# Running sums of a state-space mixer turned and spread by 32-row products, with two gate products set between its states

## The edit

The running sums of a tile are now made once with heads on partitions: `da` is first copied into `spread`, where each of four quarters of 32 columns holds four heads, and one product with the upper triangle gives `acumT`. VectorE multiplies that by a small diagonal pattern (`diag4`) into `rows4`, where a row is zero except in its own head's block. A product of ones over 32 rows of it then spreads four heads' sums over all partitions; four such products, one for each quarter of the rows, give the four exponent tiles of a token tile, and the mask is added by one product of 512 columns a tile. The second token tile's exponents come ahead of all four `ydiag` products instead of between them. `gate4` and `gate5` move from ahead of the scan's transposes to between `state1` and `yoff0`, on TensorE and on ScalarE. A filler product near the end of the front part names its bank by the list.

```diff
--- before.py
+++ after.py
@@ -95,12 +95,12 @@
     + [(f"latT{n}", "dve") for n in range(4)]
     + [(f"qup{n}", "act") for n in range(6)]
     + [(f"kvup{n}", "act") for n in range(8)]
-    + [(f"gate{n}", "act") for n in range(6)]
+    + [(f"gate{n}", "act") for n in range(4)]
     + [(f"xsT{n}", "act") for n in range(4)]
-    + [("btok", "dve"), ("cb", "dve"), ("acum", "dve")]
-    + [(x, "act" if x[0] == "a" else "dve") for x in
-       ("acumb0 acumb1 acumb2 acumb3 state0 state1 yoff0 yoff1 ydiag0 acumb4 acumb5 ydiag1 acumb6 acumb7 "
-        "ydiag2 ydiag3".split())]
+    + [("btok", "dve"), ("cb", "dve"), ("acum", "dve"), ("acumT0", "dve"), ("acumT1", "dve")]
+    + [(x, "act" if x[0] in "ag" else "dve") for x in
+       ("acumb0 acumb1 acumb2 acumb3 state0 state1 gate4 gate5 yoff0 yoff1 acumb4 acumb5 acumb6 acumb7 "
+        "ydiag0 ydiag1 ydiag2 ydiag3".split())]
     + [(f"qT{n}", "act") for n in range(6)]
     + [(f"kT{n}", "act") for n in range(6)]
     + [("gate6", "act"), ("gate7", "act")]
@@ -163,6 +163,8 @@
         brouter = sb("brouter", [P, EXPERTS])
         trig = sb("trig", [P, 2, TT, ROPE // 2])
         stat = sb("stat", [P, 64])
+        spread = sb("spread", [P, TT, P])
+        diag4 = sb("diag4", [P, 4])
         qkstat = sb("qkstat", [P, 2, TT, AH])
         krsum = sb("krsum", [P, TT])
         sp = sb("sp", [P, 8, TT, HEADS])
@@ -239,6 +241,7 @@
         rope_v = carve(2048, lm_at)[0].rearrange("p (s h n) -> p s h n", s=8, h=AH)
         dump = carve(2048, lm_at)[0].rearrange("p (n c) -> p n c", n=4)
         sq = carve(1536, y_at)[0]
+        rows4 = carve(1024, y_at + 1024)[0].rearrange("p (t h l) -> p t h l", t=TT, h=4)
         rope_g = carve(1024, y_at)[0].rearrange("p (s h n) -> p s h n", s=4, h=AH)
         y = y_.rearrange("p (t n) -> p t n", t=TT)
         front.close()
@@ -301,6 +304,7 @@
         dt_one = sem("dt_one")
         dt_ln = sem("dt_ln")
         dt_done = sem("dt_done")
+        da_spread = sem("da_spread")
         padded = sem("padded")
         conv_done = sem("conv_done")
         silu_done = sem("silu_done")
@@ -655,7 +659,7 @@
                 t, s = n % 2, n // 2
                 act.activation(gate[:, t, 512 * s:512 * s + 512], product(act, f"gate{n}"), ACT.Sigmoid).then_inc(emptied["act"], 1)
 
-            for n in range(6):
+            for n in range(4):
                 merge_gate(n)
 
             act.wait_ge(silu_done, 3)
@@ -669,6 +673,9 @@
 
             for n in range(8):
                 t = n // 4
+                if n == 4:
+                    merge_gate(4)
+                    merge_gate(5)
                 src = product(act, f"acumb{n}")
                 if n >= 4:
                     act.wait_ge(filled, INDEX[f"ydiag{(n - 4) // 2}"] + 1)
@@ -848,6 +855,7 @@
                 dve.tensor_scalar(stat[:, b], stat[:, a], 1.0 / n, EPS, ALU.mult, ALU.add).then_inc(done, 1)
 
             dve.memset(stat[:, 58:59], 1.0).then_inc(one, 1)
+            settle(dve.memset(spread[:, :, :], 0.0))
             dve.wait_ge(x_sq, TT)
             mean_eps(slice(0, 2), slice(2, 4), D, x_ms)
             dve.wait_ge(x_rt, 1)
@@ -893,6 +901,11 @@
             dve.scalar_tensor_tensor(out=sp[:, 5, :, :], in0=sp[:, 0, :, :], scalar=-1.0,
                                      in1=vec16[:, 1, :].unsqueeze(1).to_broadcast([P, TT, HEADS]),
                                      op0=ALU.mult, op1=ALU.mult).then_inc(dt_done, 1)
+            dve.wait_ge(dt_done, 1)
+            dve.tensor_copy(spread[:, :, :].rearrange("p t (r n) -> p t r n", r=4)[:, :, :, 0:4],
+                            sp[:, 5, :, :].rearrange("p t (r n) -> p t r n", r=4)).then_inc(da_spread, 1)
+            dve.wait_ge(consts, 1)
+            dve.tensor_reduce(diag4[:, :], ident[:, :].rearrange("p (r n) -> p n r", r=4)[:, 0:4, :], AX.X, ALU.add)
 
             for c in range(XC):
                 dve.wait_ge(emptied["act"], ORDINAL[f"xbc{c // 2}"] + 1)
@@ -947,6 +960,10 @@
             cum = src[:, 0:2 * HEADS].rearrange("p (t h) -> p t h", t=TT)
             settle(dve.tensor_scalar(sp[:, 6, :, :], cum, -1.0, None, ALU.mult))
             dve.tensor_tensor(sp[:, 7, 0, :], src[:, 2 * HEADS:3 * HEADS], sp[:, 6, 0, :], ALU.add).then_inc(emptied["dve"], 1)
+
+            for t in range(TT):
+                dve.tensor_tensor(rows4[:, t, :, :], product(dve, f"acumT{t}")[:, 0:P].unsqueeze(1).to_broadcast([P, 4, P]),
+                                  diag4[:, :].unsqueeze(2).to_broadcast([P, 4, P]), ALU.mult).then_inc(emptied["dve"], 1)
 
             def decayed_product(n):
                 t, g = n // 4, (n % 4) // 2
@@ -1315,7 +1332,7 @@
                 for t in range(TT):
                     tokens_product(f"gate{2 * s + t}", hT, t, (slot, slot + 1), 0, 512)
 
-            for s in range(3):
+            for s in range(2):
                 gate_products(s, slot)
                 slot += 2
 
@@ -1345,16 +1362,21 @@
                 pe.matmul(o[:, HEADS * t:HEADS * t + HEADS], upper[:, :], sp[:, 5, t, :], start=True, stop=True)
             pe.matmul(o[:, 2 * HEADS:3 * HEADS], ones[:, :], sp[:, 5, 0, :], start=True, stop=True).then_inc(filled, 1)
 
-            def cumulated(n):
-
-                t = n // 4
-                o = begin(f"acumb{n}")
-                for hh in range(4):
-                    h = 4 * (n % 4) + hh
-                    v = o[:, P * hh:P * hh + P]
-                    pe.matmul(v, sp[:, 5, t, h:h + 1].to_broadcast([P, P]), upper[:, :], start=True, stop=False)
-                    ins = pe.matmul(v, identb[:, :], causal[:, :], start=False, stop=True)
-                ins.then_inc(filled, 1)
+            pe.wait_ge(da_spread, 1)
+            for t in range(TT):
+                o = begin(f"acumT{t}")
+                pe.matmul(o[:, 0:P], spread[:, t, :], upper[:, :], start=True, stop=True).then_inc(filled, 1)
+
+            def cumulated(t):
+
+                o = [begin(f"acumb{4 * t + r}") for r in range(4)]
+                pe.wait_ge(emptied["dve"], ORDINAL[f"acumT{t}"] + 1)
+                for r in range(4):
+                    rows = slice(32 * r, 32 * r + 32)
+                    pe.matmul(o[r], ones[rows, :], rows4[rows, t, :, :].rearrange("p h l -> p (h l)"), start=True, stop=False)
+                for r in range(4):
+                    pe.matmul(o[r].rearrange("p (h l) -> p h l", h=4), identb[:, :], causal[:, :].unsqueeze(1).to_broadcast([P, 4, P]),
+                              start=False, stop=True).then_inc(filled, 1)
 
             def state(g):
                 o = begin(f"state{g}")
@@ -1376,22 +1398,18 @@
                                         start=True, stop=True)
                 ins.then_inc(filled, 1)
 
-            for n in range(4):
-                cumulated(n)
+            cumulated(0)
             pe.wait_ge(xdt_done, 1)
             for g in range(GROUPS):
                 state(g)
+            gate_products(2, slot)
+            slot += 2
             pe.wait_ge(emptied["dve"], ORDINAL["state1"] + 1)
             for g in range(GROUPS):
                 from_state(g)
-            ssd_out(0)
-            cumulated(4)
-            cumulated(5)
-            ssd_out(1)
-            cumulated(6)
-            cumulated(7)
-            ssd_out(2)
-            ssd_out(3)
+            cumulated(1)
+            for n in range(4):
+                ssd_out(n)
 
             pe.wait_ge(q_done, TT)
             for n in range(6):
@@ -1512,7 +1530,7 @@
             def keep_busy(n):
 
                 for k in range(n):
-                    pe.matmul(pst[:, 0:TOKENS], mT[:, k, 0:P], mT[:, k, :], start=True, stop=True)
+                    pe.matmul(bank("x2T2")[:, 0:TOKENS], mT[:, k, 0:P], mT[:, k, :], start=True, stop=True)
 
             residual(0)
             residual(1)
```

## The computation

```python
a_cum = jnp.cumsum(da, axis=-1)
seg = a_cum[..., :, None] - a_cum[..., None, :]
lmat = jnp.exp(jnp.where(tri, seg, -jnp.inf))
cb = jnp.einsum('bclgn,bcsgn->bgcls', cc, bc)
y_diag = jnp.einsum('bgecls,bcsgep->bclgep', cb[:, :, None] * lmat, xdt)
decay_states = jnp.exp(a_cum[..., -1:] - a_cum)
states = jnp.einsum('bcsgn,bgecs,bcsgep->cbgepn', bc, decay_states, xdt)
...
y_off = jnp.einsum('bclgn,cbgepn,bgecl->bclgep', cc, prev, jnp.exp(a_cum))
...
g = jax.nn.sigmoid(gate_logits.astype(jnp.float32)).astype(x.dtype)
merged = g[..., :d] * y_ssd + g[..., d:] * y_mla
```

## Where the time went without the edit

| what | value |
|---|---|
| median of 3 runs | 1279.62 us (1278.7 to 1281.95) |
| profiled execution, its time / its span | 1281.98 us / 1280.3 us |
| 0 to 176 us: TensorE / VectorE / GpSimd busy | 165.70 / 64.59 / 42.37 us |
| 176 to 213 us (the scan and the turning of q and k): TensorE busy, granted clock | 32.45 us, 0.95 |
| 360 to 1280 us (experts): DMA share | 1.00, 421 GB/s |
| first four exponent tiles (`acumb0` to `acumb3`) on TensorE | 179.65 to 185.16 us |
| scan's last product ends, turning of q starts | 207.6 us, 207.44 us |
| granted clock, 190:192 / 192:194 / 194:196 us | 0.84 / 0.50 / 0.80 |
| ScalarE: exponentials of one exponent tile | 1.14 to 1.15 us |
| VectorE: L944 copy / L945 copy / L948 / L949 | 0.42 / 0.69 / 0.18 / 0.17 us |
| VectorE: one decay product (L954), alone / beside GpSimd | 0.69 us / about 2.2 us |

### Profiler output for the unedited kernel

The page is one execution under the profiler, slowest core; times in us unless marked ns, Lnnn a source line. Parts: engine busy times, 40 slices in busy tenths (PEclk is TensorE's granted clock), DMA queues, the critical chain, the costliest instruction groups (busy, mean ns, idle before and its releaser), DMA issues.

```text
span 1280.3 us, 14505 instructions
## 1 busy us (share of the span) xinstructions
PE 1205.0 (94%) x5145; PEld 479.3 (37%) x5145; DVE 372.2 (29%) x792; ACT 229.6 (18%) x472; POOL 60.8 (5%) x59
## 2 busy tenths in 40 slices
PE   7999989999999999999999999988999999999887
PEld 4864457554543333333233223222322332232222
DVE  1431663231243222322222222322222232223222
ACT  1212235211231121121012002101210120021011
POOL 1001670000110000000000000000000000000000
PEclk9999999999999999999999999999999999999999
DMA  7445330239379999999999999999999999999997
GB/s 270 148 168 167 132 132 1 67 137 423 129 293 426 427 426 428 428 427 428 427 428 428 427 428 427 427 428 427 428 428 427 428 427 428 428 427 428 427 427 296
DMA packets 78139, 444.86 MB, mean 347 GB/s; under 512 B 8800, under 2 KB 11232, under 8 KB 28960
## 3 DMA queue, kind: packets, MB, share of 16 engines
q1 hardware_dynamic: 75568, 443.64, 83.8%
q10 hardware_dynamic: 2544, 0.87, 0.3%
HBM read 443.44 MB, written 1.05 MB: 347 GB/s over the span
## 4 chain that ended last, share of the span: by engine, by line
PE 52%; SPq 25%; DMA 18%; issue 2%; DVE 2%; ACT 0%; DVEq 0%
SPq L419 25%; PE bank L1263 15%; PE bank L1565 14%; DMA raw_more<-in_w_gate_up 13%; PE bank L1587 6%; DMA raw<-in_w_gate_up 4%; PE bank L1286 3%; PE bank L1551 2%; PE bank L1610 2%; PE bank L1491 2%; PE bank L1596 1%; PE bank L1445 1%; PE bank L1375 1%; PE bank L1355 1%; PE bank L1444 0%
## 5 line engine op out<-in xcount | busy, mean ns | idle before, releaser
L1565 PE MATMUL bank<-raw_more,x_ 128*64 128x512 f32 x1296 | 307.9, 602 | 19.4 <-DMA raw_more<-in_w_gate_up 17.7
L1263 PE MATMUL bank<-raw,arena 128*128 128x512 f32 (+2 forms) x452 | 190.9, 583 | 2.3 <-DVE arena L912 1.0
L1565 PE MATMUL bank<-raw,x_ 128*64 128x512 f32 x752 | 179.9, 603 | 10.4 <-DMA raw<-in_w_gate_up 9.4
L1565 PEld LDWEIGHTS bank<-raw_more,x_ 128*64 128x64 f32 x1296 | 81.4, 136 | 195.5 <-issue 119.5
L1587 PE MATMUL bank<-raw_more,mid 128*64 128x512 f32 x624 | 147.1, 600 | 7.7 <-DMA raw_more<-in_w_down 6.6
L1164 DVE TENSOR_TENSOR resid<-bank,resid 128x512 f32<-128x512 f32 x132 | 84.9, 686 | 207.0 <-PE bank L1610 207.0
L1263 PEld LDWEIGHTS bank<-raw,arena 128*128 128x128 f32 x452 | 86.8, 194 | 100.9 <-issue 91.5
L1587 PE MATMUL bank<-raw,mid 128*64 128x512 f32 x400 | 93.5, 600 | 11.1 <-DMA raw<-in_w_down 11.1
L1182 DVE TENSOR_TENSOR gu<-bank,bgu 128x512 f32<-128x512 f32 x64 | 44.2, 691 | 199.7 <-PE bank L1596 199.7
L751 ACT ACTIVATE sg<-gu 128x256 f32<-128x256 f32 x64 | 26.6, 415 | 396.9 <-DVE gu L1185 396.9
L1155 DVE TENSOR_SCALAR give<-slot_no,posl,gatel 128x128 f32<-128x128 f32 x70 | 20.9, 343 | 238.5 <-PE bank L1603 233.4
(11 more groups left out here) (265 smaller groups left out, 757.4 us busy)
## 6 DMA issues: line engine op xcount, KB each, us to landing
raw_more<-in_w_gate_up SPq DMA_DIRECT2D x162, 1024.0 KB, 26.0
raw<-in_w_gate_up SPq DMA_DIRECT2D x94, 1024.0 KB, 26.3
raw_more<-in_w_down SPq DMA_DIRECT2D x78, 1024.0 KB, 26.0
raw<-in_w_down SPq DMA_DIRECT2D x50, 1024.0 KB, 26.3
raw<-in_w_in SPq DMA_DIRECT2D x18, 1024.0 KB, 6.0
raw<-in_w_ssd_out SPq DMA_DIRECT2D x4, 1024.0 KB, 6.1
raw<-in_w_mla_out SPq DMA_DIRECT2D x4, 1024.0 KB, 6.1
raw<-in_w_o SPq DMA_DIRECT2D x4, 1024.0 KB, 11.9
```

Source lines behind the costliest of these rows:

```text
L1263: ins = pe.matmul(o[:, 0:width], src[:, k, P * t:P * t + P], front_slot(s)[:, kk, c0:c0 + width], start=(k == 0), stop=(k == total - 1))
L1565: ins = pe.matmul(pgu[hf][CAP * part:CAP * part + CAP, :], xT[:, k, i, :], w[:, a:a + 512], start=(k == 0), stop=(k == KD - 1))
```

## On the chip

The kernel needs nearly the same time, 0.44% more.

The kernel with the change takes 1286.41 us in the median of six runs (1284.64 to 1289.0), the kernel before 1280.59 us in six runs beside them (1278.7 to 1281.95). The ratio is 1.0044, 95% interval 1.0032 to 1.0056: slower by 0.44%, 5.8 us between the medians. The profiled execution took 1286.82 us, with a span of 1285.1 us. The forecast was 1281.0 us with "no change" as the likeliest case, so the time is 1.4 us above the upper end of its range, 1285.0 us.

What follows compares the result with a forecast made beforehand. TensorE was taken to bound the scan, weight transfers the experts. States from 179.3 us, gates to 196.5, state outputs 198.3, second exponents 200.3, outputs 208.7, against 207.44: about 1.3 us later, so 1281.0 us, range 1276.5 to 1285.0.

Steps and rivals of the forecast that it cites:

- no change: Whole kernel: the time stays within 0.3% of the kernel before, chance 0.66; faster had 0.14, slower 0.20.
- That the gates fill one wait and uncover two: TensorE's scan: moved gates fill 4.38 us before state outputs; idle stretches near 6 and 5 us open for VectorE and GpSimd.
- That four 32-row products share the array: Decay exponents on TensorE: four products together 1.1 us, mask products 0.9 us, so 2.0 us a tile instead of 5.5.
- The strongest way to slower: Scan: 32-row products run serially, 3.4 us a tile, and both idle stretches leave the clock halved for longer; 1285.5 us.
- States and gates after the waits, 17.2 us, to about 196.5 us: TensorE's scan: states from 179.3 us take 2 to 3.4 us, gates 13.7 to 14.5 us, ending about 196.5 us.
- Then outputs, 8.4 us, since their second half now waits for ScalarE's exponentials (1.15 us a tile) and VectorE: End of the scan on TensorE: after second exponents end at 200.3 us, outputs take 8.4 us, ending near 208.7 us.
- The sum, 1.3 us later than before at the end of the scan: TensorE's scan: the added terms end near 208.7 us, against 207.44 us before, about 1.3 us later.
- That a delay in the scan reaches the end one for one: From scan to experts: time gained or lost shifts the start of the expert stage, bound by weight transfers, one for one.

## Looking back

### Why the prediction was wrong

The main cause of the measured 0.44% is the move of the two gate products. With that move alone, on the old form of the sums, the kernel took 1286.33 us against 1281.38 us before (ratio 1.0042, 1.0029 to 1.0054). With the whole change but the gates put back it took 1279.49 us (0.9994, 0.9981 to 1.0007). The gates fill one wait of 4.38 us, and by leaving their old place they uncover waits of 4.86 us for VectorE and 4.37 us for GpSimd, which start their part of the scan only when queries and keys are rotated. Each of these waits leaves TensorE at 1.2 GHz for the products behind it, and so does a third one, of 1.67 us, which the prediction did not have.

- **That the gates fill one wait and uncover two:** right, in size too. The forecast had waits near 6 and 5 us; they were 4.86 and 4.37 us. States were forecast at 179.3 us and started at 179.53 us.
- **That four 32-row products share the array:** right. The forecast gave 1.1 us for four and 0.9 us for the mask products; in the second token tile, at full clock, the chain has 1.07 and 0.97 us. Four products of full height at the gates' rate of 0.86 us would be 3.4 us, so the gain is 3.2-fold. The Trainium skill, in "TensorE: Matmul & The Clock Gate", section "Measured speedup vs the span model", gives 3.07-fold for four row tiles of 512 columns; the trace agrees nearly. The strongest way to slower that was named had two parts: these products in series, which did not happen, and the clock halved for longer behind both waits, which did.
- **States and gates after the waits, 17.2 us, to about 196.5 us:** they took 18.2 us, to 197.7 us. The lower clock was foreseen as something that may happen and priced at its middle; the states took 3.78 us (forecast 2 to 3.4) and the gates, by the chain, 14.56 us (forecast 13.7 to 14.5), above the upper end of both terms.
- **"Then outputs, 8.4 us, since their second half now waits for ScalarE's exponentials (1.15 us a tile) and VectorE":** this step failed. From the first output to the turning of q it took 11.1 us (201.47 to 212.55). Two terms were left out. The sigmoids of the moved gates now stand between two sets of exponentials, so ScalarE loads a table again, 1.28 us; the load came behind the release of the exponent buffers, not in ScalarE's idle time ahead of it. That made a wait of 1.67 us on TensorE out of one of 0.39 us, and behind it the clock fell a third time: the last output product group (`ydiag3`) took 3.64 instead of 1.97 us, and the turning of q, which the sum did not hold at all, 4.1 instead of 2.6 us. With the sigmoid of these two gates replaced by an exponential the kernel took 1283.7 us (1.0021, 1.0005 to 1.0037); in its profiled execution, the fastest of its eleven, the outputs took 8.2 us, close to the forecast, and k was turned 4.25 us sooner.
- **The sum, 1.3 us later than before at the end of the scan:** counted from the transposes that open the part, it was 4.9 us at the turning of q and 6.4 us at the turning of k. Of the 5.1 us that were missed, 1.0 us lie in states and gates, 2.7 us in the outputs and 1.5 us in the turning of q, to within 0.1 us.
- **That a delay in the scan reaches the end one for one:** right from the expert stage on, which took 922.4 us both times. Before it, 1.8 of the 6.4 us came back in the profiled pair, most of it in the attention, where the same 16 records of one output projection took 7.96 us before and 6.92 us after, because the clock fell there only before (0.71 from 234 to 237 us). In the six other kernels, each with the move or the new sums in it, they took 6.92 us twice and 8.53 to 9.50 us four times, so no run shows this to be a gain of the change.

How much is the clock, and how much the table? With products of no use in the three waits, which delayed nothing but the states, by 0.4 us, the changed kernel took 1284.01 us (1.0016, 1.0002 to 1.0030). The lowered clock behind the waits is thus 0.28%, 3.6 us, of the 0.44%, good to about 0.2% by an estimate from the two intervals. With the first two waits filled and no second table load as well it took 1282.46 us, 1.0006 (0.9991 to 1.0021), no more than before, and turned q 1.0 us later than the kernel before. So the waits as such are nearly paid for by the 4.38 us filled and by the cheaper sums; what made the change slower is what they did to the clock, and the table load that lengthened one of them. The two shares overlap, since the load also sets the length of the third wait. With the old sums the table load costs nothing, as TensorE has sums to make beside it, and the move alone is still as slow: there the cheap sums are missing instead.

The Trainium skill, in "TensorE: Matmul & The Clock Gate", section "What's actually happening", says that a gate sets the array's clock by how busy TensorE has been recently. The rows agree: 0.50 behind the waits, and 1.00 once they were filled with useless work. In "ScalarE: Activation LUTs", section "What ACT_TABLE_LOAD costs", it gives about 1283 ns for a load, and about 2.66 us for a switch with the drain that goes with it; the trace has 1.28 us for the load, and without the load the third wait was shorter by just these 1.28 us.

What is not settled: the new sums alone turned q 2.0 us sooner in one profile, but their total of 0.9994 has an interval that holds both that gain and nothing. Nor is it known which waits bring the clock down. It stayed up behind waits of 1.90 us (gates put back) and 1.82 us (waits filled) ahead of the states, and fell in the outputs behind waits of 1.67 and 0.32 us, once even of 0.40 and 0.32 us.

### What to carry to other kernels

Before moving work into a wait, ask what it hid where it stood: list when the other engines' inputs for the next products are ready, and count the waits that open there, each with the products behind it at the lower clock. An engine that alternates between two functions pays a table load where the function returns. In this kernel one such load ran ahead of the engine's idle time and another behind it, on the chain, so read from a trace on which side it falls. A sum of a stretch must run past the last wait to the first products after it, here the turning of q.

### What was not expected of the hardware

Products of no use made the kernel faster: 12 products, about 10.9 us of work by their rows, put into waits saved 3.6 us. And the clock does not seem fixed by the program. The kernel before is one program, and of its 33 runs the six fastest (1278.0 to 1278.6 us) have a mean granted clock of 0.998 and the four slowest (1284.5 to 1285.1 us) one of 0.993. An estimate: 0.005 of 1281 us is 6.4 us, about what lies between the two groups. With waits of 0.39 and 0.40 us on the same products one profiled execution kept 1.00 and another, of a kernel that differs only ahead of the gates, fell to 0.50; and the 16 records of one output projection, the same in all kernels, took 6.92 to 9.50 us in the profiles of eight kernels. This may be a good part of the spread of 3 to 8 us between the runs of one kernel here, and may be why a gain of 2 us could be read in a trace but not in the medians.
